# Up projection over all token pairs before any down projection, in a hybrid encoder block on eight cores

### What does this kernel compute?

```python
D_MODEL, D_FF, SEQ, N_META = 2048, 5632, 2048, 16   # 2064 tokens per core

r = r + rmsnorm(mixer_block(rmsnorm(r, g1), ...), p1)
h = rmsnorm(r, g2)
ff = conv_ffn(h, w_up, conv_w, conv_b, w_down)
r = r + rmsnorm(ff, p2)

def causal_dwconv(a, conv_w, conv_b):        # width 3, along the tokens
    out = conv_b
    for j in range(3):
        out = out + ap[:, j:j + L] * conv_w[j]
    return out

def conv_ffn(h, w_up, conv_w, conv_b, w_down):
    a = causal_dwconv(h @ w_up, conv_w, conv_b)
    gate, val = jnp.split(a, 2, axis=-1)
    return (jax.nn.gelu(gate, approximate=True) * val) @ w_down
```

### What does the change do?

All 132 U units come before any D unit. For the first 11 weight sets (`EARLY`) groups 0 and 1 use one set together and group 2 loads it again later; from set 11 on all three groups use each set, so there are 55 loads and sums of up weights in place of 132. The seven-piece operands of all three groups are resident (`ur`, `us`); three of the pieces are now made by VectorE once per group (`u_pieces`), not by GpSimd chunk by chunk. The activation (four pieces of it) goes to DRAM (`actS`) and comes back per phase, six phases of 8 D units with 11 pairs each; VectorE makes its three differences then (`d_pieces`). The down projection has two parts in place of three, so 48 units. The down weights are cast to bf16 in DRAM once (`cast_down`, beside the U units) and loaded from there on ScalarE's queue. The second tap of the value half and the product gate times value move from ScalarE and GpSimd to VectorE; GpSimd keeps the two-column halo. The final normalization of groups 0 and 1 runs beside the D units of the next group, and its output goes through a ring of rows (`row`).

```diff
...
-PARTS = ((0, 8), (8, 8), (16, 6))
+PART = 11
...
             units.append(("G", g, c, 0))
         steps += [("flush", len(units) - 1), ("wout", g)]
+    order = [(g, j) for j in range(EARLY) for g in range(2)] + [(2, j) for j in range(EARLY)]
+    order += [(g, j) for j in range(EARLY, NJ) for g in range(3)]
+    for g, j in order:
+        steps.append(("unit", len(units)))
+        units.append(("U", g, j, 0))
     for g in range(3):
-        for part, js in enumerate((range(0, 18), range(18, 34), range(34, 44))):
-            for j in js:
-                steps.append(("unit", len(units)))
-                units.append(("U", g, j, 0))
-            if part == 2:
-                steps.append(("flush", len(units) - 1))
+        for part in range(2):
             for op in range(8):
                 steps.append(("unit", len(units)))
                 units.append(("D", g, part, op))
@@ -155,11 +156,29 @@
...
+    if nxt >= NSET:
+        return nxt, (), (), ()
+    m, pos = len(MEMBERS[SET[i]]), i - MEMBERS[SET[i]][0]
+    if nxt == SD0:
+        return nxt, (), (), (1, 3, 2, 4) if pos == m - 1 else ()
+    if m == 1:
+        return nxt, (1, 3), (2, 4), ()
+    if m == 2:
+        return (nxt,) + (((1, 3), (), ()), ((2,), (4,), ()))[pos]
+    return (nxt,) + (((1,), (3,), ()), ((2,), (), ()), ((4,), (), ()))[pos]
 
 
 def build_program(known):
@@ -197,7 +226,7 @@
     pool_w = dt("pool_w", [128, 2048], "ExternalInput")
...
-        POST[first + 1] = (("C", g), "mean 1")
-        for c in range(16):
-            POST[first + 2 + c] = (("C", g), ("out", c))
+        first = INDEX["D", g + 1, 0, 0]
+        for n_, chunk in enumerate((range(0, 4), range(4, 6), range(6, 8), range(8, 10), range(10, 12), range(12, 14),
+                                    range(14, 16))):
+            POST[first + 1 + n_] = (("C", g), ("out" if n_ else "mean", chunk))
 
...
 
-            g, j = UNITS[i][1:3]
...
+            if i >= U0 + 2:
+                p.wait_ge(dve_done, ("act", i - 2))
+            e.activation(out=cg[i % 2][:].rearrange("p t n -> p (t n)"), in_=u[:, 0, 2:2 + TW], func=AF.Identity,
+                         scale=cvec[:, C_CW2 + j:C_CW2 + j + 1], bias=cvec[:, C_CB + j:C_CB + j + 1]).then_inc(
+                act_done, T.mark(act_done, ("tap 2g", i)))
...
             p.wait_ge(dve_done, ("c22", i))
             p.wait_ge(act_done, ("c21", i))
-            p.wait_ge(pool_done, ("carried", i))
...
+            e.activation(out=cv[i % 2][:].rearrange("p t n -> p (t n)"), in_=u[:, 1, 2:2 + TW], func=AF.Identity,
+                         scale=cvec[:, C_CW2 + jv:C_CW2 + jv + 1],
                          bias=cvec[:, C_CB + jv:C_CB + jv + 1]).then_inc(act_done, T.mark(act_done, ("tap 2v", i)))
-            e.activation(out=tv[:], in_=u[1][:, 1:1 + TW], func=AF.Copy,
-                         scale=cvec[:, C_CW1 + jv:C_CW1 + jv + 1]).then_inc(
-                act_done, T.mark(act_done, ("tap 1v", i)))
...
+                p.wait_ge(got_wd, 15)
+            else:
+                p.wait_ge(pe_done, ("P", i - 3 if d >= 3 else D0 - 1, 4))
+                if d >= 3:
+                    p.wait_ge(dve_done, ("sum", w - 3, 4))
+            k, g, a, b = UNITS[i]
+            r = (a * 8 + b) * 128
+            e.dma_start(out=dsrc[d % 3][:], in_=wdS[r:r + 128, :]).then_inc(got_dsrc[d % 3],
+                                                                           T.mark(got_dsrc[d % 3], w, 16))
...
 
-        def sums_of(i, which):
-
-            if i >= NU:
+        def sums_of(w, which):
+
+            if not which:
                 return
-            n = NPAIR[i] * 128
-            s, o = src[i % 3], sums[i % 2]
-            p.wait_ge(got_src[i % 3], i)
...
+            if k == "D":
+                s, o = dsrc[d % 3], dsum[d % 2]
+                p.wait_ge(got_dsrc[d % 3], w)
+                behind = MEMBERS[w - 2][-1] if d >= 2 else D0 - 1
+            else:
+                s, o = src[w % 3], sums[w % 2]
+                p.wait_ge(got_src[w % 3], w)
...
+        def d_pieces(f, vs):
+
...
+                for r, k0, k1 in ((ra[f % 2], 0, 8), (rb[f % 2], 8, PART)):
+                    x = [r[:, :, u, :] for u in range(4)]
+                    dst, a, b = {3: (da[3][:, k0:k1, :], x[3], x[0]), 5: (x[3], x[2], x[3]),
+                                 4: (da[4][:, k0:k1, :], x[2], da[3][:, k0:k1, :]),
+                                 6: (da[6][:, k0:k1, :], x[1], da[4][:, k0:k1, :])}[v]
+                    ins = e.tensor_tensor(out=dst, in0=a, in1=b, op=ALU.subtract)
+                ins.then_inc(dve_done, T.mark(dve_done, ("d piece", f, v)))
...
             if k == "D" and a:
-                p.wait_ge(dve_done, (name + (" add" if a == 2 else ""), INDEX["D", g, a - 1, b]))
+                p.wait_ge(dve_done, (name, INDEX["D", g, 0, b]))
...
         def conv_value(i):
             jv = NJ + UNITS[i][2]
-            p.wait_ge(pool_done, ("add v", i))
-            e.scalar_tensor_tensor(out=cv[:], in0=up[i % 2][1][:, 0:TW], scalar=cvec[:, C_CW0 + jv:C_CW0 + jv + 1],
-                                   in1=cv[:], op0=ALU.mult, op1=ALU.add).then_inc(
-                dve_done, T.mark(dve_done, ("conv v", i)))
-
-        def act_pieces(i):
-
-            if i is None or UNITS[i][2] % 2 == 0:
-                return
+            u, c = up[i % 2], cv[i % 2][:].rearrange("p t n -> p (t n)")
+            p.wait_ge(act_done, ("tap 2v", i))
+            e.scalar_tensor_tensor(out=c, in0=u[:, 1, 1:1 + TW], scalar=cvec[:, C_CW1 + jv:C_CW1 + jv + 1], in1=c,
+                                   op0=ALU.mult, op1=ALU.add).then_inc(dve_done, T.mark(dve_done, ("tap 1v", i)))
+            p.wait_ge(dve_done, ("tap 1v", i))
+            e.scalar_tensor_tensor(out=c, in0=u[:, 1, 0:TW], scalar=cvec[:, C_CW0 + jv:C_CW0 + jv + 1], in1=c,
+                                   op0=ALU.mult, op1=ALU.add).then_inc(dve_done, T.mark(dve_done, ("conv v", i)))
...
+        def activated(i):
+
             g, j = UNITS[i][1:3]
-            A = act[pair_slot(g, j // 2)]
-            p.wait_ge(pool_done, ("act", g, j, 1))
-            for v, x0, x1, before in ((5, 2, 3, None), (3, 3, 0, None), (4, 2, 3, 3), (6, 1, 4, 4)):
-                if before is not None:
-                    p.wait_ge(dve_done, ("act", g, j - 1, before))
-                e.tensor_tensor(out=A[:, v, :], in0=A[:, x0, :], in1=A[:, x1, :], op=ALU.subtract).then_inc(
...
+                p.wait_ge(dve_done, ("h2", 2, 7))
+            dst = staging[g][:, 1:3, :] if j % 2 else staging[g][:, 0:4:3, :]
+            e.tensor_tensor(out=dst, in0=cg[i % 2][:], in1=cv[i % 2][:], op=ALU.mult).then_inc(
+                dve_done, T.mark(dve_done, ("act", i)))
...
                 else:
                     p.wait_ge(pool_done, ("r1", g, 15))
                 for v, c, t in ((0, k, 0), (1, k + 8, 0), (2, k + 8, 1), (3, k, 1)):
                     ts = slice(t * TN, (t + 1) * TN)
-                    ins = e.scalar_tensor_tensor(out=h2c[0][:, v, :], in0=mix[:, c, ts],
+                    ins = e.scalar_tensor_tensor(out=h2c[k % 2][:, v, :], in0=mix[:, c, ts],
                                                  scalar=cvec[:, C_G2 + c:C_G2 + c + 1], in1=rstd[:, ts], op0=ALU.mult,
                                                  op1=ALU.mult)
                 ins.then_inc(dve_done, T.mark(dve_done, ("h2", g, k)))
...
                 if prev is not None:
                     output(prev, "c12")
-                sums_of(i + 1, (2, 4))
-                act_pieces(o)
+                sums_of(nxt, second)
+                if o is not None:
+                    activated(o)
+                if kind(i) == "D" and UNITS[i][3] == 0 and i > D0:
+                    d_pieces(phase(i), (6,))
                 post_piece(i)
+                if kind(i) == "D" and UNITS[i][3] == 7 and phase(i) < 5:
+                    d_pieces(phase(i) + 1, (3, 5))
                 output(i, "c11")
+                if kind(i) == "D" and UNITS[i][3] == 7 and phase(i) < 5:
+                    d_pieces(phase(i) + 1, (4,))
+                sums_of(nxt, third)
+                if i == D0 - 1:
...
+        def cast_down(n):
+
+            cast_load(got_wd, n, wdS[n * 128:(n + 1) * 128, :], w_down[n * 128:(n + 1) * 128, :])
...
-        def add_value(i):
-            p.wait_ge(act_done, ("tap 1v", i))
-            e.tensor_tensor(out=cv[:], in0=cv[:], in1=tv[:], op=ALU.add).then_inc(
-                pool_done, T.mark(pool_done, ("add v", i)))
...
-            for t, v in enumerate(((0, 3), (1, 2))[j % 2]):
-                ts = slice(t * TN, (t + 1) * TN)
-                e.tensor_tensor(out=A[:, v, :], in0=cg[j % 2][:, ts], in1=cv[:, ts], op=ALU.mult).then_inc(
-                    pool_done, T.mark(pool_done, ("act", g, j, t)))
+            if i >= U0 + 2:
+                p.wait_ge(dve_done, ("conv g", i - 2))
+                p.wait_ge(dve_done, ("conv v", i - 2))
+            else:
```

(96 more changed lines are left out.)

547 lines of the change are left out of this document (284 added, 263 removed).

### What does the profiler show before the change?

One profiled execution on the slowest core, in us unless ns is written; L12 is line 12 of the kernel. 1 busy time (PEld: TensorE's weight loads), 2 busy tenths in 40 slices (PEclk: granted clock), 3 DMA queues, 4 the chain that ended last, 5 costly groups with the idle time before them and its releaser, 6 DMA issues.

```text
span 4300.7 us, 65111 instructions; the slowest of 8 cores (4276.3 to 4300.7 us)
## 1 busy us (share of the span) xinstructions
PE 3399.0 (79%) x21685; PEld 2108.3 (49%) x21685; DVE 2731.4 (64%) x4016; ACT 1482.2 (34%) x2520; POOL 1693.3 (39%) x2096
## 2 busy tenths in 40 slices
PE   3689998749997888879566979777988877798973
PEld 1355655425664555546333546444555544465542
DVE  4474545434427426442665797789688869969777
ACT  2245555432232123213332342334243434434231
POOL 0011102212236335434764453456354546636244
PEclk9899999879999899989888999899999989999987
DMA  9732121156778678776545656566666667765663
GB/s 180 110 62 44 42 49 39 27 106 119 134 149 181 116 164 169 138 141 123 131 83 101 115 98 117 124 123 147 123 105 111 104 133 135 141 119 99 116 127 82
DMA packets 189799, 486.66 MB, mean 113 GB/s; under 512 B 18968, under 2 KB 84760, under 8 KB 188440
## 3 DMA queue, kind: packets, MB, share of 16 engines
q0 software_dynamic: 90432, 325.66, 44.8%
q1 hardware_dynamic: 99040, 156.84, 14.0%
HBM read 742.59 MB, written 65.45 MB: 188 GB/s over the span
## 4 chain that ended last, share of the span: by engine, by line
PE 39%; DVE 18%; issue 13%; POOL 11%; DMA 11%; ACT 7%; DVEq 0%; POOLq 0%; SPq 0%; ACTq 0%
PE ps L574 18%; PE ps L386 6%; DMA h2S<-h2c 5%; PE ps L653 5%; POOL act L1641 4%; PE ps L393 3%; PE ps L606 3%; DVE cv L1331 2%; DVE cg L1322 2%; DVE up L1303 2%; ACT cg L893 2%; DVE sums L1276 2%; PE ps L519 2%; PE ps L448 1%; ACT cp L839 1%
## 5 line engine op out<-in xcount | busy, mean ns | idle before, releaser
L574 PE MATMUL ps<-bp,src 128*128 128x344 bf16 x5760 | 996.4, 324 | 304.8 <-ACT cp L839 304.4
L574 PEld LDWEIGHTS ps<-bp,src 128*128 128x128 bf16 x5760 | 572.3, 102 | 674.1 <-issue 377.0
L574 PE MATMUL ps<-bp,sums 128*128 128x344 bf16 x4320 | 718.8, 317 | 47.7 <-DVE up L1303 41.1
L839 ACT ACTIVATE cp<-ps 128x344 f32<-128x344 f32 x756 | 333.4, 451 | 1179.7 <-PE ps L574 532.0
L1276 DVE TENSOR_TENSOR sums<-src 128x1024 bf16<-128x1024 bf16 (+1 forms) x504 | 600.4, 1191 | 33.8 <-DMA src<-w_down 23.7
L574 PEld LDWEIGHTS ps<-bp,sums 128*128 128x128 bf16 x4320 | 431.0, 101 | 290.3 <-issue 65.9
L574 PE MATMUL ps<-act,src 128*128 128x344 bf16 x2112 | 364.2, 323 | 95.9 <-ACT cp L839 94.2
L386 PE MATMUL ps<-hT,slabA 128*128 128x344 bf16 x2304 | 398.8, 316 | 14.9 <-ACT ub L741 12.6
L1189 DVE TENSOR_TENSOR T<-ps,cq 128x512 f32<-128x512 f32 (+4 forms) x360 | 216.2, 605 | 230.5 <-PE ps L448 172.2
L803 ACT ACTIVATE PT<-T,negc 128x512 bf16<-128x512 f32 (+4 forms) x360 | 234.4, 654 | 291.1 <-DVE T L1189 134.1
L1303 DVE TENSOR_TENSOR up<-ps,cp 128x344 f32<-128x344 f32 x396 | 196.8, 508 | 208.9 <-PE ps L574 107.2
(11 more groups left out here) (130 smaller groups left out, 4975.8 us busy)
## 6 DMA issues: line engine op xcount, KB each, us to landing
src<-w_up POOLq DMA_DIRECT2D x132, 768.0 KB, 7.3
src<-w_g POOLq DMA_DIRECT2D x48, 768.0 KB, 9.3
src<-w_down POOLq DMA_DIRECT2D x48, 768.0 KB, 7.6
src<-w_up POOLq DMA_DIRECT2D x132, 256.0 KB, 5.1
slabP<-w_ap POOLq DMA_DIRECT2D x48, 512.0 KB, 7.8
slabP<-w_out POOLq DMA_DIRECT2D x48, 512.0 KB, 5.3
xt<-x SPq DMA_DIRECT2D x6, 2752.0 KB, 26.0
xc<-x SPq DMA_DIRECT2D x48, 344.0 KB, 6.0
```

The source lines that it names most:

```text
L574: ins = e.matmul(bank(bk)[:, 0:TN], lhsT=wt[:, k * 128:(k + 1) * 128], rhs=rhs, start=(k == 0 and which in (1, 5, 2)), stop=(k == n - 1), ...
L839: e.activation(out=cp[m - 1][:], in_=bank(i % 2)[:, 0:TN], func=AF.Copy).then_inc(act_done, T.mark(act_done, (f"copy {m}", i)))
```

### How fast was the old version?

| what | value |
|---|---|
| median of the runs | 4300.08 us |
| profiled execution, its own time | 4302.47 us |
| its span on the slowest core | 4300.7 us (the cores: 4276.3 to 4300.7) |
| TensorE matmuls | 3399.0 us busy, 79%, 21685 instructions |
| VectorE | 2731.4 us, 64% |
| ScalarE | 1482.2 us, 34% |
| GpSimd | 1693.3 us, 39% |
| granted TensorE clock, mean | 0.920 of full speed |
| first U unit on TensorE | 2000.3 us |

### Did it help?

New time over old: 0.899, so faster.

The kernel after takes 3868.5 us in the median of 9 runs, against 4300 us before. The ratio is 0.899 with a 95% interval of 0.8977 to 0.9003, so about 434 us are gone (0.101 x 4300).

What follows compares the result with a forecast made beforehand. VectorE's in-order queue was taken to set the pace of the slow ffn stages. Terms 220 + 974 + 573 + 35 + 55 gave 1857 us in place of 2300; with some 15 us from the gate stage, 3840 us, range 3750 to 3980.

Steps and rivals of the forecast that it cites:

- 2.8 us of sums off a unit: Up units: VectorE does about 2.8 us fewer sums and roughly 1.9 us more taps and product, about 7.5 us per unit.
- VectorE's queue sets the pace in the slow stages: Ffn from 2000 us: TensorE waits about 392 us on ScalarE's PSUM copies, which wait for VectorE's in-order program.
- a stretch of 0.166 us per matmul: Kernel before, 2345 to 2500 us: TensorE did 935 matmuls in 155 us at a granted clock of 1.00.
- The faster sums: Weight sums on VectorE: 1.19 us in the mean, expected near 0.7 us beside an idle GpSimd.
- An up unit at 8.7 us in the steady stage: Up units after the first 20: 112 units at 8.7 us make 974 us.
- The first units: About 20 up units beside the normalization of group 2, at 11 us each, make 220 us.
- The stages ahead of the up units: Gate stage: gains some 15 us from GpSimd's lighter normalization.
- The down units and the tail: End of the ffn: 3696 down matmuls at 0.155 us make 573 us, turnovers 35, tail about 55 unchanged.
- The way to a slower kernel: Up units take 13 us through VectorE's chain and store and reload waits; ends about 4400 us; slower given 0.02.

### Why was the prediction right, and where its reasons were wrong?

The forecast was 3840 us, with 3750 to 3980 us as its range, and the kernel takes 3868.5 us, 10% less than 4300. That the number came out so well is in part luck: three large errors in its terms nearly cancel, and two of its reasons do not hold.

**The main cause is that the second tap and the product left GpSimd, together with a second buffer for the value half (`cv`) that the move brought; the fewer weight sums come second.** With only that changed, the kernel before took 4127 to 4140 us in place of 4315 to 4316, about 180 us less, of the 434 us measured. With only the sums of 77 units left out it took 4234 and 4270 us, some 64 us less in an interval that includes zero, and 80 to 90 us less on the four cores with an unchanged clock. With both it took 4042 to 4050 us, 270 us less, so the two nearly add up. The prediction counted it the other way: it took 2.8 us of sums off a unit, put 1.9 us of taps and product on, and gave GpSimd's relief only a share through faster sums. Its step "VectorE's queue sets the pace in the slow stages" was incomplete. VectorE was indeed 90% busy there, but with the sums gone it was busy for 48 of 100 us and an up unit still took 9.5 us, because ScalarE waited for GpSimd's product before the next copy out of PSUM. A second limit lay just under the first, and removing either alone gave a unit of 9.4 or 9.5 us in place of 10.5; removing both gave 8.2. The prediction also read a stretch of 0.166 us per matmul as VectorE's fast stage; that stretch held down units, and up units alone ran at 0.188.

**The faster sums were forecast rightly.** The prediction expected 0.7 us for a sum beside an idle GpSimd, against 1.19 in the mean. The same instruction takes 1630 ns beside GpSimd's tap and product and 681 ns without them. With VectorE's differences of the activation, which were held up too, this gave back 2.6 us per unit, more than the 1.8 us that moved over, so VectorE's load per unit fell from 9.5 to 8.9 us although it had been given more to do.

**An up unit at 8.7 us in the steady stage was 0.5 us too much.** In the 99 units from 2383 to 3198 us TensorE stands still for less than 6 us in all: 8.2 us each. By the forecast these would have been 861 us; they took 815, so the term was 46 us too large.

**The first units were far too cheap in the sum.** The prediction had 20 units at 11 us beside the last normalization, and the next 13 at 8.7 us: 333 us. They took 450 us, from 1933 to 2383 us, 117 us more. The larger part was shown to be the 16 casts of down weights: they were issued among those units, on the queue of the up weights, and a weight load took 15.4 us to land in place of 8.0, a store on another queue 10.5 in place of 3.0. With the casts 44 units later and nothing else changed the 33 units take 367 us, 83 less, and the kernel takes 3807 to 3811 us, 57 us less than the kernel after. The other 34 us are there without the casts: the first 11 units, beside the normalization, take 13.5 us each in place of 11, and 13.7 with the casts away. The prediction did not look at where the change puts new transfers; it called the stored activations and reloads small and left the casts out.

**The stages ahead of the up units gained 67 us, not 15.** The first up result comes at 1937.9 us in place of 2005.3. The prediction took the gain from GpSimd's lighter normalization, that is from the differences of the h2 pieces (the normalized input of the up units) that it no longer makes, and that reason is wrong: with them and the single buffer put back into the kernel after, the first up result came at 1933.7 us. It was the store. Before, each h2 piece went to DRAM in two stores of 688-byte runs, which took 9.9 us from issue to landing, and the next piece waited for them, 72 us in all ahead of the first up result. With the same stores written as one run per partition each, in the kernel before, they landed in 4.3 us, the waits fell to 46 us, and the first up result came 39 us earlier. The kernel after makes one store per piece and has no such wait there; the other 28 us fit that, but no run shows it.

**The down units and the tail were sized well**: 614 us from 3198 to 3812 us against 573 + 35, and some 50 us of tail against 55.

Together, on core 3: -46 + 117 - 52 + 6 - 5 = +20, and the three large errors nearly cancel. The way to a slower kernel that the prediction named, up units of 13 us by a longer chain on VectorE and by waits for transfers, came for a quarter of the units: the first 33 did take 13.6 us each, beside the normalization and the casts, but the other 99, with the same chain on VectorE, took 8.2.

Of the 434 us, 270 are shown as taps, product and sums, and 39 as the layout of the h2 store. The remaining 28 us ahead of the first up unit, and about 96 us behind it, go with the rest of the change: all up units ahead of the down units, no flush between them, two down parts in place of three. Since the early casts cost 57 us, that rest must be worth some 150 us behind the first up unit, nearly as much as the main cause; its parts were not undone one by one. Nor is it settled how the 180 us divide. In two like stages an up unit lost 0.6 us of VectorE's load and 0.5 us of VectorE's idle time; whether the second buffer for `cv` alone would have given the latter, with the product still on GpSimd, was not run. With GpSimd kept busy for nobody in the kernel after, the hold-ups were only 0.6 us per unit, and the kernel took about 20 us more.

### What carries over to other kernels?

Where an engine in the middle of the chain is 90% busy, ask what limits the stage when that engine's load is taken away; if a second limit is just below, one relief alone gives only a part (here 9.4 or 9.5 us in place of 10.5, and 8.2 with both), and work may be worth moving onto the busy engine when that breaks a round trip and ends the hold-ups by its neighbour. Change buffers and engines in separate runs, or it stays open which of the two broke the round trip. Compare the duration of one and the same instruction with its neighbour busy and idle (here 1630 and 681 ns) before charging for a move. When a change adds one-time transfers, place them where the DMA share is low (0.34 here in the saturated stage, 0.90 in the one that had them), and write small pieces to DRAM in one run per partition.

### What did the runs show of the hardware that was not expected?

- A store of 688-byte runs, two per piece, landed after 9.9 us in the median; the same bytes in runs of 2752 and 2064 bytes landed after 4.3 us. Run length is not all: the kernel after stores one run of 2752 bytes per piece, and this took 9.3 us in the median with two buffers and 2.6 us with one.
- The size of the hold-up between GpSimd and VectorE depends on the program around it: 3.7 us of GpSimd's work per unit cost VectorE 2.6 us in the kernel before, and 3.2 us of it cost 0.6 us in the kernel after, where VectorE makes a third of the sums and none of the differences in that stage.
- Casts from DRAM to DRAM on GpSimd's queue slowed transfers on another queue too: a 344 KB store on SyncE's queue landed after 10.5 us beside them and after 3.0 without them.
- TensorE held a granted clock of 1.00 through 815 us on core 3, with less than 6 us of stops in all; in the first 450 us of the ffn, with stops, the mean was 0.85.
